# Weight sums of a 7-product FFN moved from GpSimd to VectorE, and the first operations of the attention in another order

## The chip, the cores and the metric

One Trainium2 chip, 8 cores. Each core runs the same program on one of the eight prompts and 16 of the 128 samples, and nothing is exchanged between cores. The metric is the device time of the slowest core in microseconds; lower is better.

## The reference

A decoder step of two layers, width 1024, sequences of 2048, with RMSNorm before and after every sub-layer. Cut to what matters here:

```python
def swiglu(x, w13, w2):                       # D_FF = 2816, in both layers
    a, b = jnp.split(x @ w13, 2, axis=-1)
    return (jax.nn.silu(a) * b) @ w2

# layer 0: mixer A (chunked spatial gating), then swiglu
# layer 1: mixer B (gated linear attention), then swiglu
q, k, v, g_out, r = split(x @ w_in)
log_a = log_sigmoid(r @ w_gate_up + b_gate) / 16
# per head and chunk: b = cumsum(log_a); S = exp(b_last) S + (k exp(b_last - b))^T v
o = rms_norm(o, out_norm_g) * silu(g_out);  y = o @ w_out
x = x + rms_norm(m, norm_g[i, 1]);  h = rms_norm(x, norm_g[i, 2]);  x = x + rms_norm(swiglu(h), norm_g[i, 3])
```

## The kernel before

Every engine has its own program, an order written out by hand (`prog_pe`, `prog_act`, `prog_dve`, `prog_pool`, `prog_sp`), and waits on semaphores that count named steps: `x.then_inc(*sig.up(key))` on one side and `e.wait_ge(*sig.at(key))` on the other. An engine does its program strictly in order, so whatever stands behind a waiting instruction waits too. GpSimd (POOL) computes the powers for the norms (`pout`, `pin`), issues the weight DMAs (`bring`, `bring_pair`) and makes some copies and sums; SP issues the DMAs of rows.

**The first half of the FFN** (`x @ w13`). The 22 column blocks of 128 are taken in pairs `n`; a pair's weights lie in one of three buffers `raw` (16 x 256 per partition, four quarters A11, A12, A21, A22). Pairs below `HEADP` (1 in layer 0, 2 in layer 1) and the last go the plain way (`f_unit`). Pairs `HEADP` to 9 are done by a scheme with seven products in place of eight for a 2x2 block product, over three column groups `g` of 344 and their partners `3 + g`. One `(n, f, g)` is a set `s_`: 28 matmuls of 344 columns, 54 sets in layer 0 and 48 in layer 1. It takes sums of weights (`wsum` and, in place, A12 - A22 and A21 - A11 in `raw`) and sums of activations (`hsum`, five per group, `h_sum`).

Per set PE does `two_alone` (products `m5`, `m4`), then `two_last` of the set before (`a1`, `b2`), then `three_on` (`b1`, `a2`, `m145`). ScalarE copies `m5` and `up` and takes two SiLUs. VectorE does `m4_less_m5` (-> PSUM, wanted by `three_on`), `mul_1` and `mul_2` (the gating), `a2_less_b1` (-> `dif`) and `seed_b2` (-> PSUM, wanted by `two_last`). All of them are `tt`, one helper, line 1405 in the profile; the tiles tell them apart: `ps<-ps,m5s`, `gh<-gh,ps`, `dif<-ps,upb`, `ps<-ps,dif`, `hsum<-hT`.

The five weight sums of the first product pair (`HEADP`) are made by VectorE in the head (`early_sum`), those of all later pairs by GpSimd (`w_sums`, lines 2029 to 2034), behind the DMA issue of the next pair. The `h_sum` of group 2 stand in `f_inner` of VectorE, in sets 1 to 3.

**The second half** (`w2_first`, `w2_tile`, `w2_last`) goes by tiles of 128 rows; the last three tiles, 13 to 15, are done slab by slab of `w2`, and the last tile's part of slab `kg` is the mark `("w2", kg)` for which GpSimd waits before it brings a slab of the attention into the same place. In `prog_pool` the five brings stand ahead of `pout(5, 13)`.

**The attention** has eight pairs of tiles (`for p in range(NPAIR)`) behind a preamble written out by hand. `gate_unit(t)` takes a PSUM bank, `exp_g` and `ln_g` on ScalarE turn it into `Lb`, and that frees the bank. Banks 0 to 3 are handed out in turn by `PB()`: a unit waits until the fourth unit before it has been read. Exp/Ln and SiLU lie in different tables of ScalarE, so each change costs an ACT_TABLE_LOAD; Square and Copy cause none. `out1`, `out2`, `in1` on VectorE and `sq_out`, `sq_in`, `hbc` on ScalarE are the norms of a tile; tiles 13, 14, 15 of the FFN hold PSUM banks 2-3, 4-5 and 0-1 until their `out2`.

Of the kernel before, what the change touches and what calls it, by code (L numbers as in the profile page):

```python
# [89 lines left out]
TAILP = NPR - 1  # L90
# [31 lines left out]
def build_program():  # L122
# [185 lines left out]
    with contextlib.ExitStack() as es:  # L308
# [68 lines left out]
        def prog_pe(e):  # L377
# [250 lines left out]
            def two_alone(li, s_, n, f, g):  # L628
# [4 lines left out]
                if n == HEADP[li]:  # L633
                    e.wait_ge(*v_hs.at(("w", li)))
                else:
                    e.wait_ge(*p_ws.at((li, n)))
# [62 lines left out]
            def w2_last(s_, tl):  # L699
# [26 lines left out]
                for kg in range(2, 6):  # L726
                    for t in tl:
                        part(t, kg)
# [40 lines left out]
            def gate_unit(t):  # L769
                b = take(e, ("g", t), PB(), [(a_exp, ("Lb", t))])  # L770
# [174 lines left out]

            vg_unit(0, "V", 1, [6])
            vg_unit(0, "V", 0, [7])
            r_unit(0, [3])
            vg_unit(1, "V", 0, [2])
            gate_unit(0)  # L950
# [3 lines left out]
            gate_unit(1)  # L954
# [21 lines left out]
            for p in range(NPAIR):  # L976
                a, b_, n0, n1 = 2 * p, 2 * p + 1, 2 * p + 2, 2 * p + 3
                first, more, early = p == 0, p + 1 < NPAIR, p + 2 < NPAIR
                js = SJ.get(p, ())
                at_unit(a)  # L980
# [8 lines left out]
                if more: r_unit(p + 1)  # L989
# [56 lines left out]
        def prog_act(e):  # L1046
# [232 lines left out]

            def s_bf(t):  # L1280
# [37 lines left out]
            sq_out(5, 13)  # L1318
            sq_out(5, 14)
            sq_out(5, 15)  # L1320
            sq_in(5, 13, xof(5, 13))
            sq_in(5, 14, xof(5, 14))
            hbc(5, 13, xof(5, 13), free_hb(5, 13))
            exp_g(0)
            v_copy(1)
            sq_in(5, 15, xof(5, 15))
            ln_g(0)
            v_copy(0)
            exp_E(0)
            hbc(5, 14, xof(5, 14), free_hb(5, 14))  # L1330
            v_copy(2)
            hbc(5, 15, xof(5, 15), free_hb(5, 15))
            exp_g(1)
            ln_g(1)
# [10 lines left out]
            for p in range(NPAIR):  # L1345
# [9 lines left out]
                if not first: hbc(6, a - 2, xof(6, a - 2), free_hb(6, a - 2))  # L1355
                if not first: sq_out(6, a - 1)
# [46 lines left out]
        def prog_dve(e):  # L1403
# [226 lines left out]
            def w_sum(li, k):  # L1630

                n = HEADP[li]
# [4 lines left out]
                if k == 3:  # L1637
                    e.wait_ge(*v_hs.at(("new", li)))
# [265 lines left out]
            v_copy(0)
# [13 lines left out]
            for p in range(NPAIR):  # L1918
                a, b_, n0, n1 = 2 * p, 2 * p + 1, 2 * p + 2, 2 * p + 3
                first, more, early = p == 0, p + 1 < NPAIR, p + 2 < NPAIR  # L1920
                js = SJ.get(p, ())
                at_mask(a)
# [6 lines left out]
                if more: r_copy(p + 1)  # L1929
# [75 lines left out]
        def prog_pool(e):  # L2005
# [18 lines left out]
            def w_sums(li, n):  # L2024

                e.wait_ge(*landed_raw[n % 3].at((li, n)))
                R, W = raw[n % 3], wsum[n % 2]
                A11, A12, A21, A22 = R[:, 0:4, :], R[:, 4:8, :], R[:, 8:12, :], R[:, 12:16, :]
                e.tensor_tensor(out=W[:, 0:4, :], in0=A11, in1=A12, op=ALU.add)
                e.tensor_tensor(out=W[:, 4:8, :], in0=A21, in1=A22, op=ALU.add)  # L2030
                e.tensor_tensor(out=W[:, 8:12, :], in0=A11, in1=A22, op=ALU.add).then_inc(*p_ws.up((li, n, "new")))
                e.wait_ge(*p_ws.at((li, n, "new")))
                e.tensor_tensor(out=A12, in0=A12, in1=A22, op=ALU.subtract)
                e.tensor_tensor(out=A21, in0=A21, in1=A11, op=ALU.subtract).then_inc(*p_ws.up((li, n)))

            def f_weights(li):
# [533 lines left out]
```

## Time and profile before

| what | value |
|---|---|
| time, median of 3 runs | 1626.04 us (1622.8 to 1626.05) |
| the profiled execution's own time | 1623.62 us |
| its span, slowest core (of 1617.8 to 1622.0) | 1622.0 us |
| PE / PEld busy | 1571.9 us (97%) / 917.3 us (57%) |
| VectorE (DVE) busy | 891.6 us (55%), 1639 instructions |
| ScalarE (ACT) busy | 627.4 us (39%) |
| GpSimd (POOL) busy | 417.8 us (26%) |
| mean granted TensorE clock | 0.993 |
| GpSimd's weight sums (lines 2029, 2030, 2031, 2033, 2034), 15 of each | 161.6 us |
| VectorE's weight sums in the two heads, 10 | 6.5 us |

All times in the rows are microseconds from the start of the span. Matmuls are pipelined: the next may start before the end that a row shows, so spacing is read from start to start. A bracket at a row's end is the idle time of the engine before it and what ended it.

### The profile page before, as it was taken

The numbers are of one execution on the slowest core, as the hardware profiler recorded it, in microseconds if no ns is written. First come the engines' busy times: TensorE is split into PE (matmuls) and PEld (weight loads), VectorE is DVE, ScalarE is ACT, GpSimd is POOL, SyncE is SP. The second block draws the span as 40 slices with busy tenths as digits, with TensorE's granted clock in tenths as the row PEclk, the third lists the DMA queues.
The fourth block names the chain that finished last, engine by engine and source line by source line (L and its number), as shares of the span: only waits on it lengthen the run. The fifth ranks groups of instructions, "written<-read, shape, count | busy, mean of one in ns | idle before, by whom it ended". The sixth has DMA issues, their size and how long they took to land.

```text
span 1622.0 us, 32094 instructions; the slowest of 8 cores (1617.8 to 1622.0 us)
## 1 busy us (share of the span) xinstructions
PE 1571.9 (97%) x10356; PEld 917.3 (57%) x10356; DVE 891.6 (55%) x1639; ACT 627.4 (39%) x1234; POOL 417.8 (26%) x451
## 2 busy tenths in 40 slices
PE   8999999999899999999999999998998999999998
PEld 5544665545566666544446566665665666664443
DVE  4787654556766665134435666666666666632232
ACT  4433333444244444133335555555432444421111
POOL 2324200111353550211112223324213535310000
PEclk9999999999999999999999999999999999999999
DMA  9884820335242430974395233348244424256222
GB/s 226 153 116 68 129 55 16 133 140 124 36 51 29 53 43 12 164 165 121 113 171 133 89 113 111 108 115 170 75 86 53 53 27 54 27 100 148 104 106 104
DMA packets 114690, 157.93 MB, mean 97 GB/s; under 512 B 7938, under 2 KB 82980, under 8 KB 114532
## 3 DMA queue, kind: packets, MB, share of 16 engines
q0 software_dynamic: 69536, 55.94, 25.7%
q1 hardware_dynamic: 44848, 99.89, 19.6%
q8 instruction: 92, 1.51, 0.4%
q14 instruction: 66, 0.54, 0.1%
q10 hardware_dynamic: 148, 0.05, 0.0%
HBM read 168.09 MB, written 43.71 MB: 131 GB/s over the span
## 4 chain that ended last, share of the span: by engine, by line
PE 89%; DMA 4%; issue 2%; ACT 2%; DVE 2%; POOL 0%; DVEq 0%; ACTq 0%; POOLq 0%; SPq 0%
PE ps L624 26%; PE ps L562 13%; PE ps L568 13%; PE ps L522 7%; PE ps L428 6%; PE ps L804 6%; PE ps L790 3%; PE ps L614 3%; PE ps L618 3%; DMA slotk<-ffn_w 2%; PE ps L390 2%; PE ps L741 2%; PE ps L710 1%; DMA slotk<-sg_w_in 1%; PE ps L528 1%
## 5 line engine op out<-in xcount | busy, mean ns | idle before, releaser
L2063 POOL TENSOR_TENSOR stat<-stat,mhalf 128x1 f32<-128x1 f32 (+1 forms) x170 | 104.4, 620 | 735.9 <-DVE stat L1417 352.5
L624 PE MATMUL ps<-hsum,raw 128*128 128x344 bf16 x1632 | 275.6, 311 | 12.9 <-DVE ps L1405 12.7
L624 PEld LDWEIGHTS ps<-hsum,raw 128*128 128x128 bf16 x1632 | 159.9, 98 | 94.4 <-issue 15.1
L1405 DVE TENSOR_TENSOR gh<-gh,ps 128x344 bf16<-128x344 bf16 x264 | 126.4, 510 | 118.3 <-PE ps L618 58.4
L624 PE MATMUL ps<-hT,wsum 128*128 128x344 bf16 x816 | 153.2, 310 | 0.5 <-DVE hsum L1405 0.4
L1417 DVE TENSOR_SCALAR stat<-stat 128x1 f32<-128x1 f32 x63 | 9.6, 152 | 260.6 <-ACT hb L1058 240.7
L1058 ACT ACTIVATE hb<-ps 128x1024 bf16<-128x1024 f32 x60 | 61.1, 1018 | 210.9 <-PE ps L568 171.9
L522 PE MATMUL ps<-hT,slot 128*128 128x512 bf16 (+2 forms) x640 | 123.2, 338 | 1.0 <-DVE vg L1556 1.0
L562 PE MATMUL ps<-slotk,gh 128*128 128x512 bf16 x550 | 122.8, 379 | 0.0
L568 PE MATMUL ps<-slotk,gh 128*128 128x512 bf16 x550 | 122.8, 379 | 0.0
L804 PE MATMUL ps<-slot,hT 128*128 128x512 bf16 x512 | 118.5, 379 | 2.1 <-ACT Vt L1254 0.8
L428 PE MATMUL ps<-slotk,hT 128*128 128x512 bf16 x464 | 102.8, 379 | 0.1
L624 PEld LDWEIGHTS ps<-hT,wsum 128*128 128x128 bf16 x816 | 74.2, 98 | 49.1 <-issue 18.4
L1405 DVE TENSOR_TENSOR hT<-ps,vecs 128x1024 bf16<-128x1024 bf16 (+2 forms) x76 | 80.0, 1062 | 35.8 <-PE ps L390 35.6
L2020 POOL DMA_DIRECT2D raw<-ffn_w x44 | 39.5, 902 | 229.6 <-PE ps L624 193.7
L562 PEld LDWEIGHTS ps<-slotk,gh 128*128 128x128 bf16 x550 | 53.6, 98 | 64.9 <-issue 0.4
L568 PEld LDWEIGHTS ps<-slotk,gh 128*128 128x128 bf16 x550 | 53.4, 98 | 62.4
L1405 DVE TENSOR_TENSOR ps<-ps,m5s 128x344 f32<-128x344 f32 x102 | 53.5, 525 | 62.7 <-ACT m5s L1158 62.1
L1173 ACT ACTIVATE gh<-ps 128x344 bf16<-128x344 f32 x102 | 46.6, 457 | 94.1 <-DVE dif L1405 94.1
L522 PEld LDWEIGHTS ps<-hT,slot 128*128 128x128 bf16 x640 | 59.1, 98 | 38.3 <-issue 1.4
L614 PE MATMUL ps<-hT,raw 128*128 128x344 bf16 x480 | 79.8, 309 | 0.4 <-issue 0.3
L618 PE MATMUL ps<-hT,raw 128*128 128x344 bf16 x480 | 79.8, 309 | 0.0
(254 smaller groups left out, 2619.8 us busy)
## 6 DMA issues: line engine op xcount, KB each, us to landing
xb<-xr SPq DMA_DIRECT2D x47, 512.0 KB, 3.7
raw<-ffn_w POOLq DMA_DIRECT2D x44, 512.0 KB, 9.8
xr<-xb SPq DMA_DIRECT2D x42, 512.0 KB, 2.8
slotk<-ffn_w POOLq DMA_DIRECT2D x10, 1024.0 KB, 25.3
Sch<-st_in SPq DMA_DIRECT2D x16, 512.0 KB, 5.2
sts<-Sch SPq DMA_DIRECT2D x16, 512.0 KB, 4.2
xb<-xp SPq DMA_DIRECT2D x15, 512.0 KB, 3.5
yp<-xb SPq DMA_DIRECT2D x15, 512.0 KB, 2.7
```

What stands on the lines that cost most here:

```text
L428: x = e.matmul(ps(b), hT[:, kc, tcols(t)], v_w(nb, kc), start=kc == 0, stop=kc == 7)
L522: x = e.matmul(ps(b + 1, n), W[:, kc, (cc % 4) * 128:(cc % 4) * 128 + 128], hT[:, kc, c0:c0 + n], start=kc == 0, stop=kc == 7)
L562: x = e.matmul(ps(b), act(k), wts(k)[:, 0:512], start=k == 0, stop=k == nk - 1)
L568: x = e.matmul(ps(b + 1), act(k), wts(k)[:, 512:1024], start=k == 0, stop=k == nk - 1)
L614: x = e.matmul(ps(b, NG), R[:, kc, fs], hT[:, kc, gcols(g)], start=kc == 0, stop=kc == 7)
L618: x = e.matmul(ps(b, NG), R[:, 8 + kc, fs], hT[:, kc, gcols(g)], start=kc == 0, stop=kc == 7)
L624: x = e.matmul(ps(b, NG), w[:, k0 + kc, fs], moving(kc), start=first and kc == 0, stop=kc == 3, skip_group_check=not first)
L790: x = e.matmul(ps(b, 256, off=i * 256), slot(W)[:, kc, h * 128:h * 128 + 128], hT[:, kc, p * 256:p * 256 + 256], start=kc == 0, stop=kc == 7)
L804: x = e.matmul(ps(b), hT[:, kc, tcols(t)], slot(W)[:, kc, :], start=kc == 0, stop=kc == 7)
L1058: e.activation(out=junkw[:, :] if last else hb[t % 2][:, :], in_=ps(b, 1024), func=AF.Square, scale=1.0 / 32, accum_out=st(t, 0)).then_inc ...
L1405: return e.tensor_tensor(out=out, in0=a, in1=b, op=op)
L2063: e.tensor_tensor(out=st(t, b, n), in0=st(t, a, n), in1=mhalf[:, 0:n], op=ALU.pow).then_inc(*p_pow.up(key))
```

## The change

The sums of all product pairs are made by VectorE (`w_sum(li, n, k)`), one behind each `a2_less_b1` of five of the six sets of the pair before; GpSimd makes none. Each sum has its own mark, and PE waits for the marks 0, 2 and 4 in `two_alone`, `three_on` and `two_last`. The `h_sum` of group 2 stand one by one behind `m4_less_m5`. In `w2_last` the parts of tiles 13, 14 and 15 are staggered. In the attention, `table_exp` is a small Exp on four columns, whose table load stands where it stands; it comes once at the start and once in each pair but the last. The preamble's first operations stand in another order on four engines, and `r_unit(1)` with `r_copy(1)` is taken to the head of pair 0.

```diff
@@ prog_pe, two_alone / three_on / two_last
-                if n == HEADP[li]:
-                    e.wait_ge(*v_hs.at(("w", li)))
-                else:
-                    e.wait_ge(*p_ws.at((li, n)))
+                e.wait_ge(*v_hs.at(("w", li, n, 0)))
...
+                e.wait_ge(*v_hs.at(("w", li, n, 2)))
                 e.wait_ge(*v_ps.at(("d", li, s_)))
...
+                e.wait_ge(*v_hs.at(("w", li, n, 4)))
                 e.wait_ge(*v_ps.at(("b", li, s_)))
@@ w2_last
-                for kg in range(2, 6):
-                    for t in tl:
-                        part(t, kg)
+                for i, kg in ((0, 2), (0, 3), (1, 2), (1, 3), (0, 4), (2, 2), (1, 4), (0, 5), (2, 3), (1, 5), (2, 4),
+                              (2, 5)):
+                    part(tl[i], kg)
@@ prog_pe, attention
+            r_unit(0, [7])
             vg_unit(0, "V", 1, [6])
-            vg_unit(0, "V", 0, [7])
-            r_unit(0, [3])
-            vg_unit(1, "V", 0, [2])
-            gate_unit(0)
+            gate_unit(0, [3])
+            gate_unit(1, [7])
+            vg_unit(0, "V", 0, [2])
+            vg_unit(1, "V", 0, [4])
             vg_unit(1, "V", 1)
             vg_unit(2, "V", 1)
             cum_unit(0)
-            gate_unit(1)
             vg_unit(2, "V", 0)
             norm_t(5, 13, [6])
             vg_unit(3, "V", 0)
...
+                if first: r_unit(1)
                 at_unit(a)
...
-                if more: r_unit(p + 1)
+                if more and not first: r_unit(p + 1)
@@ prog_act
+            def table_exp(key):
+                e.wait_ge(*a_sq.last())
+                e.activation(out=junkq[:, 0:4], in_=w0q[:, :], func=AF.Exp).then_inc(*a_sq.up(("table", key)))
...
             sq_out(5, 13)
+            table_exp("start")
             sq_out(5, 14)
+            sq_in(5, 13, xof(5, 13))
             sq_out(5, 15)
-            sq_in(5, 13, xof(5, 13))
+            exp_g(0)
+            ln_g(0)
             sq_in(5, 14, xof(5, 14))
+            exp_g(1)
+            v_copy(0)
+            ln_g(1)
             hbc(5, 13, xof(5, 13), free_hb(5, 13))
-            exp_g(0)
             v_copy(1)
+            exp_E(0)
             sq_in(5, 15, xof(5, 15))
-            ln_g(0)
-            v_copy(0)
-            exp_E(0)
+            v_copy(2)
...
+                if more: table_exp(p)
                 if not first: sq_out(6, a - 1)
@@ prog_dve
-            def w_sum(li, k):
+            def w_sum(li, n, k):
...
-                x = tt(o, p, q, op)
-                if k == 2:
-                    x.then_inc(*v_hs.up(("new", li)))
-                if k == 4:
-                    x.then_inc(*v_hs.up(("w", li)))
+                tt(o, p, q, op).then_inc(*v_hs.up(("w", li, n, k)))
@@ prog_dve, f_inner
                 m4_less_m5(li, 0)
+                h_sum(li, 2, 0)
+                h_sum(li, 2, 1)
                 f_mul(li, *head_units(li)[-1])
                 a2_less_b1(li, 0)
                 for s_ in range(1, len(sets)):
                     seed_b2(li, s_ - 1)
                     m4_less_m5(li, s_)
+                    if s_ < 4:
+                        h_sum(li, 2, s_ + 1)
                     mul_1(li, s_ - 1, *sets[s_ - 1])
                     mul_2(li, s_ - 1, *sets[s_ - 1])
-                    if s_ < 4:
-                        for k in ((0, 1), (2, 3), (4,))[s_ - 1]:
-                            h_sum(li, 2, k)
                     a2_less_b1(li, s_)
+                    n, k = HEADP[li] + 1 + s_ // 6, s_ % 6 - 1
+                    if n < TAILP and k >= 0:
+                        w_sum(li, n, k)
@@ prog_dve, attention
             out1(5, 13)
+            out2(5, 13)
             out1(5, 14)
+            in1(5, 13)
             out2(5, 14)
-            out2(5, 13)
+            r_copy(0)
             out1(5, 15)
-            in1(5, 13)
+            v_copy(0)
+            in1(5, 14)
             out2(5, 15)
-            r_copy(0)
+            in1(5, 15)
             v_copy(1)
-            in1(5, 15)
             v_copy(2)
-            in1(5, 14)
-            v_copy(0)
@@ prog_pool
-            def w_sums(li, n):
...
-                    if HEADP[li] < n - 1 < TAILP:
-                        w_sums(li, n - 1)
...
             pout(5, 13)
             pout(5, 14)
+            pin(5, 13)
             pout(5, 15)
-            pin(5, 13)
             pin(5, 14)
```

**VectorE in the first sets of the FFN of layer 0.** Before, from `m4_less_m5(1)` on (`hsum_88` to `_92` are the five sums of the activations):

```order
L1405 TENSOR_TENSOR ps<-ps,m5s_87 128x344 [waits mm,acp]
L1405 TENSOR_TENSOR gh_80<-gh_80,ps 128x344 [waits mm,silu] x2
L1405 TENSOR_TENSOR hsum_88<-hT_43 128x4x344 [waits evict,mm]
L1405 TENSOR_TENSOR hsum_89<-hT_43 128x4x344
L1405 TENSOR_TENSOR dif_94<-ps,upb_93 128x344 [waits mm,acp]
L1405 TENSOR_TENSOR ps<-ps,dif_94 128x344 [waits mm,psums]
```

Now, from the same `m4_less_m5(1)` on (`raw_83` holds the weights of pair 2):

```order
L1411 TENSOR_TENSOR ps<-ps,m5s_87 128x344 [waits mm,acp]
L1411 TENSOR_TENSOR hsum_90<-hT_43 128x4x344
L1411 TENSOR_TENSOR gh_80<-gh_80,ps 128x344 [waits mm,silu] x2
L1411 TENSOR_TENSOR dif_94<-ps,upb_93 128x344 [waits mm,acp]
L1411 TENSOR_TENSOR wsum_84<-raw_83 128x1024 [waits landed_raw2]
L1411 TENSOR_TENSOR ps<-ps,dif_94 128x344 [waits mm,psums]
```

The sums of activations have moved ahead of the two `gh` products, and a weight sum has come between `dif` and the `seed_b2` that reads it; the latter recurs in five of six sets up to the last pair but one.

**PE from the last slabs of `w2` into the attention.** Before (`slotk_60` to `_62` and `_56` are slabs 2 to 5 of `w2`, `slot_45` and `_46` the weights of V):

```order
L710 MATMUL ps<-slotk_60,gh_80 128x512 x24
L710 MATMUL ps<-slotk_61,gh_80 128x512 x24
L710 MATMUL ps<-slotk_62,gh_80 128x512 x24
L710 MATMUL ps<-slotk_56,gh_80 128x512 x12
L804 MATMUL ps<-slot_46,hT_43 128x512 x8
L804 MATMUL ps<-slot_45,hT_43 128x512 x8
L765 MATMUL ps<-hT_43,Wr_175 32x256 x8
L804 MATMUL ps<-slot_45,hT_43 128x512 x8
L772 MATMUL ps<-Wg_174,rT_157 128x512
```

Now, the last six parts of `w2` and what follows:

```order
L709 MATMUL ps<-slotk_62,gh_80 128x512 x8
L709 MATMUL ps<-slotk_56,gh_80 128x512 x4
L709 MATMUL ps<-slotk_61,gh_80 128x512 x8
L709 MATMUL ps<-slotk_56,gh_80 128x512 x4
L709 MATMUL ps<-slotk_62,gh_80 128x512 x8
L709 MATMUL ps<-slotk_56,gh_80 128x512 x4
L764 MATMUL ps<-hT_43,Wr_175 32x256 x8
L803 MATMUL ps<-slot_46,hT_43 128x512 x8
L771 MATMUL ps<-Wg_174,rT_157 128x512 x2
L803 MATMUL ps<-slot_45,hT_43 128x512 x16
```

Tile 15's part of slab 4 (`slotk_62`) is now followed by four matmuls of `w2` where twelve followed it; `r_unit` has come ahead of the first `vg_unit`, and both gates stand behind one `vg_unit` where three and `r_unit` stood ahead of the first.

**ScalarE in a pair of the attention.** One piece of the difference (`hb_66<-xb_63` is `hbc`, `hb_67<-ps` is `sq_out`, `ps<-ps` is `exp_g`):

```order
-L1079 ACTIVATE hb_66<-xb_63,stat_75 128x1024
+L1287 ACTIVATE Sbf_148<-Sst_147 128x1024
+L1079 ACTIVATE hb_66<-xb_63,stat_75 128x1024
+L1282 ACTIVATE junkq_68<-w0q_76 128x4
 L1058 ACTIVATE hb_67,stat_75<-ps 128x1024
 L1227 ACTIVATE ps<-ps 128x512
```

The small Exp stands ahead of `sq_out`; nothing else moves.

## Rows read from the trace of the kernel before

**Rows 1.** PE's waits: engine, line, releaser, us in total, times, longest

```profile
PE ps L624 <- DVE ps L1405: 12.7, 3, 6.4
...
PE ps L390 <- ACT Lb L1234: 4.3, 6, 0.8
...
PE ps L846 <- ACT Lb L1234: 2.3, 5, 0.7
...
PE ps L772 <- DVE rT L1759: 1.5, 2, 0.8
```

**Rows 2.** Windows: us; busy (x) of PE, PEld, DVE, ACT, POOL; PEclk; DMA

```profile
512.60:618.60 106.00, 105.91 (x720) 68.67 (x721) 64.54 (x129) 46.62 (x103) 49.90 (x29) 1.00 0.34 41
...
1122.00:1126.00 4.00, 1.99 (x24) 1.48 (x25) 3.23 (x6) 3.85 (x13) 0.00 (x0) 0.84 1.23 251
...
1126.00:1132.00 6.00, 6.00 (x18) 2.18 (x17) 3.47 (x9) 1.50 (x4) 2.82 (x5) 0.54 1.21 248
```

**Rows 3.** Timeline of PE, layer 0: start us, us, operation, [idle before]

```profile
418.79 0.75 PE L624 MATMUL ps<-hT,wsum 128*128 128x344 bf16 x4
...
430.59 2.45 PE L624 MATMUL ps<-hsum,raw 128*128 128x344 bf16 x8 [6.37 <-DVE ps L1405]
...
444.46 0.75 PE L624 MATMUL ps<-hT,wsum 128*128 128x344 bf16 x4
```

**Rows 4.** Timeline of PE, FFN of layer 1

```profile
1229.54 0.75 PE L624 MATMUL ps<-hT,wsum 128*128 128x344 bf16 x4
...
1254.45 0.75 PE L624 MATMUL ps<-hT,wsum 128*128 128x344 bf16 x4
```

**Rows 5.** Timeline of DVE, FFN of layer 0

```profile
422.21 7.19 DVE L1405 TENSOR_TENSOR hsum<-hT 128x1376 bf16<-128x1376 bf16 x2
...
429.92 0.53 DVE L1405 TENSOR_TENSOR ps<-ps,dif 128x344 f32<-128x344 f32 x1
...
433.65 1.66 DVE L1405 TENSOR_TENSOR hsum<-hT 128x1376 bf16<-128x1376 bf16 x2
```

**Rows 6.** Timeline of POOL, the same place

```profile
426.09 2.57 POOL L2033 TENSOR_TENSOR raw<-raw 128x1024 bf16<-128x1024 bf16 x1
```

**Rows 7.** Timeline of DVE in an undisturbed product set

```profile
514.13 0.52 DVE L1405 TENSOR_TENSOR dif<-ps,upb 128x344 f32<-128x344 f32 x1 [0.53 <-ACT upb L1164]
514.75 0.53 DVE L1405 TENSOR_TENSOR ps<-ps,dif 128x344 f32<-128x344 f32 x1
```

**Rows 8.** Timeline of PE in the same set

```profile
514.96 1.91 PE L624 MATMUL ps<-hsum,raw 128*128 128x344 bf16 x12
...
516.71 0.75 PE L624 MATMUL ps<-hT,wsum 128*128 128x344 bf16 x4
```

**Rows 9.** Timeline of DVE at its own sums in the head of layer 0

```profile
403.96 0.68 DVE L1405 TENSOR_TENSOR wsum<-raw 128x1024 bf16<-128x1024 bf16 x1
404.56 0.50 DVE L1405 TENSOR_TENSOR gh<-gh,ps 128x344 bf16<-128x344 bf16 x1
```

**Rows 10.** Timeline of ACT in pair 2 of the attention

```profile
962.94 1.02 ACT L1058 ACTIVATE hb<-ps 128x1024 bf16<-128x1024 f32 x1 [2.92 <-PE ps L568]
...
964.07 1.28 ACT L1227 ACT_TABLE_LOAD   x1
```

**Rows 11.** Timeline of ACT at the end of the first FFN

```profile
835.91 1.02 ACT L1058 ACTIVATE junkw<-ps 128x1024 bf16<-128x1024 f32 x1 [20.76 <-PE ps L710]
```

**Rows 12.** Timeline of POOL at the same place

```profile
835.69 0.74 POOL L2014 DMA_DIRECT2D slotk<-gla_w_out  x1 [4.57 <-PE ps L710]
...
837.44 0.56 POOL L2063 TENSOR_TENSOR stat<-stat,mhalf 128x1 f32<-128x1 f32 x1 [1.01 <-DVE stat L1417]
```

**Rows 13.** Timeline of DVE at the same place

```profile
839.78 2.48 DVE L1430 SCALAR_TENSOR_TENSOR xb<-ps,stat,xb 128x1024 f32<-128x1024 f32 x2
```

**Rows 14.** Timeline of PE, start of the attention

```profile
842.72 0.40 PE L765 MATMUL ps<-hT,Wr 128*32 128x256 bf16 x8 [1.78 <-DVE xb L1430]
...
856.95 1.89 PE L804 MATMUL ps<-slot,hT 128*128 128x512 bf16 x8
```

More of the change, by code:

```diff
@@ L767, in r_unit, with gate_unit @@
                 x.then_inc(*mm.up(("r", p)))
-            def gate_unit(t):
-                b = take(e, ("g", t), PB(), [(a_exp, ("Lb", t))])
+            def gate_unit(t, banks=None):
+                b = take(e, ("g", t), banks or PB(), [(a_exp, ("Lb", t))])
                 e.wait_ge(*v_cp.at(("r", t // 2)))
@@ L1318, in prog_act @@
             sq_out(5, 13)
+            table_exp("start")
             sq_out(5, 14)
+            sq_in(5, 13, xof(5, 13))
             sq_out(5, 15)
-            sq_in(5, 13, xof(5, 13))
+            exp_g(0)
+            ln_g(0)
             sq_in(5, 14, xof(5, 14))
+            exp_g(1)
+            v_copy(0)
+            ln_g(1)
             hbc(5, 13, xof(5, 13), free_hb(5, 13))
-            exp_g(0)
             v_copy(1)
+            exp_E(0)
             sq_in(5, 15, xof(5, 15))
-            ln_g(0)
-            v_copy(0)
-            exp_E(0)
+            v_copy(2)
             hbc(5, 14, xof(5, 14), free_hb(5, 14))
-            v_copy(2)
             hbc(5, 15, xof(5, 15), free_hb(5, 15))
-            exp_g(1)
-            ln_g(1)
             v_copy(3)
@@ L1628, in f_mul @@
                 tt(o, o, ps(bank["fb", li, f, g], NG), ALU.mult).then_inc(*v_mul.up(("f", li, f, g)))
-            def w_sum(li, k):
-                n = HEADP[li]
+            def w_sum(li, n, k):
                 R, W = raw[n % 3], wsum[n % 2]
@@ L1637, in w_sum @@
                 if k == 3:
-                    e.wait_ge(*v_hs.at(("new", li)))
+                    e.wait_ge(*v_hs.at(("w", li, n, 2)))
                 o, p, q, op = ((W[:, 0:4, :], A11, A12, ALU.add), (W[:, 4:8, :], A21, A22, ALU.add),
@@ L1715, in early_sum @@
                 if 5 <= i < 10:
-                    w_sum(li, i - 5)
+                    w_sum(li, HEADP[li], i - 5)
                 else:
@@ L1921, in prog_dve @@
                 js = SJ.get(p, ())
+                if first: r_copy(1)
                 at_mask(a)
@@ L1928, in prog_dve @@
                 head1(a)
-                if more: r_copy(p + 1)
+                if more and not first: r_copy(p + 1)
                 if len(js) > 0: ss_upd(js[0])
@@ L2022, in bring_pair @@
                         *landed_raw[n % 3].up((li, n) if h else (li, n, "a"), 16))
-            def w_sums(li, n):
[L2026 to L2034, printed above, removed]
             def f_weights(li):
```

## The prediction

> **What bounds the kernel now.** I read four views, in this order. First PE's waits: TensorE waits seldom, and what it waits for comes in two families, VectorE in the FFN (12.7 us in three waits) and ScalarE's `Lb` in the attention (4.3 and 2.3 us) [rows 1]. Then the windows: in a stretch of 106 us of the FFN, PE is busy for 105.91 at full granted clock with 720 matmuls, 0.147 us each, so PE sets the end there, and every stall of PE is added to the end [rows 2]. Then the timelines of the places of the waits, and last those of an undisturbed stretch, to see how much slack VectorE has when PE does not wait. A product set is 28 matmuls, 28 x 0.147 = 4.12 us.
>
> **What is removed: GpSimd's sums beside VectorE's.** Between the `m5` of set 1 and that of set 5 of layer 0 there are 25.67 us (418.79 to 444.46), where four sets take 16.48: 9.2 lost [rows 3]. In layer 1 it is 24.91, 8.4 lost [rows 4]. The reader is to see why: two `h_sum` take 7.19 us where two others take 1.66 [rows 5], while GpSimd adds in SBUF [rows 6]; `a2_less_b1` and `seed_b2` queue behind them, PE stands for 6.37 us, and its next eight matmuls take 2.45 us, twice what eight take at full clock [rows 3, 5]. With no GpSimd sum left, and with the five `h_sum` of group 2 laid one by one behind `m4_less_m5`, where VectorE is idle for 41.5 of 106 us, 1.6 a set [rows 2], I take all of it: 9.2 + 8.4 = **17.6 us gained**. Low bound 15, if a late `h_sum` (0.83 each by 1.66 / 2) still costs PE something.
>
> **What is added: 75 sums on VectorE.** Eight pairs in layer 0, seven in layer 1, five sums each. On average there is room, since a sum takes 0.6 of those 1.6 us; but the average is not what counts. The new sum stands between `a2_less_b1(s)` and `seed_b2(s)`, and `two_last(s)` on PE waits for the seed. In the steady stretch `dif` starts at 514.13, the seed at 514.75, ending at 515.28 [rows 7]. PE starts 0.14 after a seed ends when it waits for one (429.92 + 0.53 = 430.45, PE at 430.59) [rows 3, 5], so the seed serves PE from 515.42. PE wants it after `m4`, the first four of the twelve matmuls that begin at 514.96, a third of their 1.75 us later: 515.54 [rows 8]. The slack is 0.12 us. A sum lasts 0.68, and what is behind it in the queue starts 0.60 after it [rows 9]; that is 0.08 before its end, and taken likewise the sum starts 0.44 behind `dif`. So the seed would start at 1.04 instead of 0.62: 0.42 late, and PE stalls 0.42 - 0.12 = 0.30. The stall comes anew in each such set, since all that follows moves with PE: 75 x 0.30 = **22.5 us lost**. Bounds: 0.42 each if there is no slack (31.5), and 0.18 if there is twice the slack (13.5). Some sets have no slack already: PE's mean spacing is 0.1471 [rows 2], but 12 matmuls without any wait take 1.75 (514.96 to 516.71), 0.1458 each [rows 8]; 28 x 0.0013 = 0.04 us a set is stall today, in which a delay of VectorE counts in full. For one set in five I take 0.42: 15 x 0.12 = 1.8 more. The FFN as a whole: -17.6 + 22.5 + 1.8 = **+6.7**. The two further waits of PE in each set are for sums done one set to one pair earlier; GpSimd's own use of the pair 2 and pair 3 weights at once shows that they have landed. They cost nothing, and if they cost 0.02 each, 204 x 0.02 = 4.
>
> **The early table load.** In a pair ScalarE loads the table for 1.28 us right behind `sq_out`, and before that it stood idle for 2.92 us [rows 10]. `table_exp` puts the load into that idle time; `exp_g`, `ln_g` and the banks that they free come 1.28 earlier. Pairs 1 to 5 lose 2.3 + 4.3 - 0.8 (one wait of the six is pair 6's) = 5.8 us to those banks [rows 1], 1.16 each, less than 1.28: **-5.8**; at worst -4.8, where the second gate's own matmul keeps `ln_g` 0.2 late. In pair 6 the stalls are longer, so the whole 1.28 comes back: **-1.3**. Behind them the granted clock is 0.54 for 6 us [rows 2]: 5.5 us at 1.2 instead of 2.4 GHz, 2.8 lost. PE was busy for 1.99 of the 4 us before it fell; with 1.3 less of idle time I expect that it doesn't fall: **-2.8** (bound 0). The row shows 1.30 us from the load's start to the exponential. The Trainium skill ("ScalarE: Activation LUTs", What ACT_TABLE_LOAD costs) has some 1.28 us for the load and 1.38 more of drain; by it another 1.4 would come back in pair 6, and the total below would be -3.5. The row has a duration for the same thing, so it is used.
>
> **The start of the attention.** `w2_last` now ends tile 13 first, but GpSimd brings the last slab only after tile 15's share of slab 4, and its power for tile 13 is queued behind that. Eight matmuls of 512 columns (1.89 us with their tail, some 1.73 without) [rows 14] now stand before this share that stood behind it. So the issue moves from 835.69 to 837.4, and the power from 837.44 to 838.1 [rows 12]: later, not earlier. Forward from there, with VectorE's 1.23 for a product with `gb` and 1.24 for an `out2` (2.48 for two) [rows 13] and ScalarE's 1.02 for a square [rows 11], 1.2 with the short read of its sum behind it: `out2(13)` ends at 840.0, `out1(14)` at 841.3, `sq_in(13)` at 841.3, `in1(13)`, `out2(14)` at 842.8, `r_copy(0)` at 843.2. PE has had `r_unit` and one `vg_unit` until 839.4 and stands until 843.35, 3.9 us; before, it stood 1.78 here [rows 14] and twice 0.8 later. Then `out2(15)` holds bank 0 for 0.6, and `v_copy(1)`, now behind `in1(15)` and so behind `exp_E(0)`, holds it for 1.4 before `vg_unit(3, "V", 0)`. `vg_unit(0, "G", 0)`, at 856.95 before, comes at 858.8: **+1.8** (bounds 0 and, with the clock lost in the gap, +4). In pair 0 `r_unit(1)` and `r_copy(1)` are ahead of their use, and PE's 0.8 for `rT` goes, one of the two waits of 1.5 [rows 1]: **-0.7** (0 to -1.4, with the next wait).
>
> **The sum.** +6.7 - 5.8 - 1.3 - 2.8 + 1.8 - 0.7 = -2.1 us. Against the profiled execution (span 1622.0, its own time 1623.6) that is 1621.5; the median shown is 1626.04, 2.4 above that execution, so I forecast 1624. About 0.2%, 3.25 us, is what a measurement of this kernel can tell from no change: this is inside it.
>
> **The rivals.**
> - *No slack before the seed: slower.* The place is the same, VectorE between `a2_less_b1` and `seed_b2`. At 0.42 a sum the FFN comes to -17.6 + 31.5 = +13.9, the whole to +5.1, and with the clock lost in the first gap and kept low in pair 6 to +10: 1631 to 1636. The sum is +3.25 from 0.39 us a sum on. For it: sets that have no slack today. Against it: the 0.12 read above. Chance 0.20.
> - *The clock of the FFN.* The trace lowers the clock when PE is idle for half of 4 us [rows 2]; here it would idle 0.3 in 4.4. If it fell for a tenth of the 75 sets, 7 x 4.12 = 29 us more, 1653. Chance 0.02. The Trainium skill ("Perfetto Trace Analysis", Matmul Optimizations) says that TensorE's power follows its use, so that matmuls should run back to back; that speaks against 75 bubbles. By it this rival is what comes; no row shows the clock fall at a gap so short.
> - *Cheaper sums: faster.* Below 0.31 us a sum, all in all, the kernel is faster by over 0.2%. With 0.26 the FFN is -17.6 + 19.5 = +1.9, and with the attention as above the whole is -6.9: 1619. Chance 0.27. For it: the attention's gains rest on waits that the profile names, and the loss at its start is my own chain of ten steps. Against it: the sets without slack.
> - *The sums are hidden altogether.* Then the change is -17.6 - 8.8 = -26, 1600. It takes a slack of 0.42, and the rows above have 0.12 [rows 7, 8]. Chance 0.06.
> - *Nothing of what is promised comes:* no, since GpSimd's sums are gone from the program; the shortest form of it is the forecast.
>
> **How the numbers follow.** No measurable change 0.45; faster 0.33 (0.27 + 0.06); slower 0.22 (0.20 + 0.02). The likeliest alone has 1623 to 1629. The range over the cases leaves out the hidden sums and the fallen clock, and reaches the middle of the slower case: 1614 to 1634.
>
> **What would show it.** In the profile after: no wait of PE over 1 us in the FFN's first sets; GpSimd without 128x1024 sums; VectorE's `wsum` and `raw` at 0.68 us, 85 in all; PE waiting for VectorE's `ps` about 75 times, 0.1 to 0.4 us each, and product sets of 4.4 us instead of 4.12, with the sixth of each pair still 4.1; in pairs 1 to 5 no wait for `Lb` over 0.3; a gap of about 4 us behind the first `vg_unit`; full clock in pair 6. Wrong it would be if the seed isn't late by 0.42, if the stall differs from 0.30 (each 0.05 is 3.8 us), or if PE's first gap in the attention is short.

## The result and the profile after

The changed kernel takes 1628.18 us (median of 18 runs; lowest 1627.23), the kernel before beside it 1625.35 (18 runs; lowest 1622.8). The ratio is **1.0020, 95% interval 1.0012 to 1.0029**: it is slower by about 0.2%, some 3.3 us, and the interval leaves "no difference" out. The prediction had -2.1 us and a ratio of 0.9987. Some executions of every kernel are slow, with a lowered clock on one die: the medians given here include them, the ratios and their intervals do not.

The slowest core is core 2 now (span 1625.7; core 6 and 1622.0 before). Lines have moved: L1405 is L1411, L765 is L764, L772 is L771, L804 is L803. This is PE's list of waits, which answers to [rows 1]:

```profile
PE ps L771 <- DVE rT L1764: 4.1, 1, 4.1
...
PE ps L803 <- issue: 2.2, 10, 0.3
PE ps L624 <- DVE ps L1411: 1.7, 5, 0.5
PE ps L562 <- DVE ogT L1411: 1.7, 1, 1.7
PE ps L923 <- POOL Snb L2214: 1.5, 1, 1.5
...
PE ps L915 <- DVE oacc L1411: 1.1, 1, 1.1
```

Both families of [rows 1] are gone, the 12.7 us in the FFN and all the waits for `Lb`. New names stand in their place: `rT` for 4.1 us, `issue`, `ogT`, `Snb`, `oacc`. The 75 small stalls in the FFN hardly show in this list (1.7 us), because a wait that ends within a matmul's modelled tail is not idle time. They are read from the timeline of a product set. VectorE, then PE, in layer 0:

```profile
427.38 0.52 DVE L1411 TENSOR_TENSOR dif<-ps,upb 128x344 f32<-128x344 f32 x1 [0.33 <-ACT upb L1164]
427.81 0.68 DVE L1411 TENSOR_TENSOR wsum<-raw 128x1024 bf16<-128x1024 bf16 x1
428.41 0.52 DVE L1411 TENSOR_TENSOR ps<-ps,dif 128x344 f32<-128x344 f32 x1
```

```profile
427.62 0.75 PE L624 MATMUL ps<-hT,wsum 128*128 128x344 bf16 x4
428.21 2.20 PE L624 MATMUL ps<-hsum,raw 128*128 128x344 bf16 x12
430.24 0.75 PE L624 MATMUL ps<-hT,wsum 128*128 128x344 bf16 x4
...
431.99 0.75 PE L624 MATMUL ps<-hT,wsum 128*128 128x344 bf16 x4
```

The seed starts 1.03 behind `dif` (0.62 in [rows 7]), and from the twelve matmuls to the next group it is 2.03 (1.75 in [rows 8]): PE stalls 0.28 in this set, and the set takes 4.37.

**Where the time went.** The table takes, in the trace before and in the other one, the start of the same group of PE's matmuls, subtracts on each of the eight cores, and gives the median over the cores of what each stretch adds. "Only" columns are experiments below.

| stretch (us in the trace before) | predicted | after | e1 FFN only | e2 attention only | e3 table only | e4 sum behind the seed | e7 power earlier |
|---|---|---|---|---|---|---|---|
| to the first set of layer 0 (413) | 0 | +0.1 | 0.0 | -0.4 | +0.3 | +0.3 | +0.4 |
| first four sets (413 to 440) | -9.2 and sums | -8.5 | -8.3 | +0.1 | +0.1 | -8.6 | -8.6 |
| rest of FFN, layer 0 (to 695) | sums | +10.5 | +10.6 | 0.0 | -0.6 | +0.4 | +0.5 |
| start of the attention (to 860) | +1.8 | +3.5 | +0.1 | +3.8 | 0.0 | +3.5 | -0.3 |
| pair 0 (to 912) | -0.7 | -0.9 | -0.5 | -0.8 | +0.6 | -0.2 | -1.1 |
| pairs 1 to 5 (to 1107) | -5.8 | -2.3 | 0.0 | -2.1 | -2.4 | -2.4 | -2.5 |
| pair 6 and the clock (to 1142) | -4.1 | +0.7 | +1.0 | +1.3 | +0.5 | +0.5 | +0.7 |
| first sets of layer 1 (to 1252) | -8.4 and sums | -8.0 | -7.8 | 0.0 | +0.4 | -8.4 | -8.0 |
| rest of layer 1 (to the end) | sums | +9.1 | +8.5 | +0.1 | +0.4 | +0.7 | +0.4 |
| all | -2.1 | +4.3 | +3.6 | +2.0 | -0.7 | -14.1 | -18.7 |

The clock is part of what the first sets give back. Between the `m5` of set 1 and of set 5 the granted clock was 0.87 before on all eight cores, and 0.86 in layer 1; after it is 1.00 in both. That is 0.13 x 25.67 and 0.14 x 24.91, some 3.4 us of the 8 in each layer.

The FFN comes to +3.1 (-8.5 + 10.5 - 8.0 + 9.1) where +6.7 was predicted, the attention to +1.0 (3.5 - 0.9 - 2.3 + 0.7) where -8.8 was.

**The start of the attention**, GpSimd and then PE:

```profile
839.79 0.74 POOL L2020 DMA_DIRECT2D slotk<-gla_w_out  x1 [1.98 <-PE ps L709]
840.54 0.57 POOL L2055 TENSOR_TENSOR stat<-stat,mhalf 128x1 f32<-128x1 f32 x1
```

```profile
839.79 0.40 PE L764 MATMUL ps<-hT,Wr 128*32 128x256 bf16 x8
...
846.10 0.78 PE L771 MATMUL ps<-Wg,rT 128*128 128x512 bf16 x2 [4.08 <-DVE rT L1764]
846.67 8.63 PE L803 MATMUL ps<-slot,hT 128*128 128x512 bf16 x32
```

The wait is as predicted, 4.08 for 3.9, and so is its cause: the load of the last slab, and the power behind it. What comes next is not: 32 matmuls take 8.63 us, where eight without their tail take 1.73, so 6.9. The windows say why (columns as in [rows 2]), and this for the slowest core:

```profile
842.00:848.00 6.00, 1.92 (x7) 0.71 (x7) 5.46 (x9) 3.60 (x7) 1.64 (x3) 0.87 1.08 174
848.00:856.00 8.00, 8.00 (x37) 3.56 (x36) 1.44 (x2) 4.35 (x8) 0.55 (x1) 0.89 1.07 220
```

PE stood from 842.0 to 846.1; behind that the granted clock fell from 2.4 to 1.2 GHz for part of the stretch. 0.13 x 6 + 0.11 x 8 = 1.7 us are lost here; over 842 to 856 seven cores show 0.88 (1.7 us) and one 0.76, where all eight showed 1.00 before. The waits themselves cost 3.5 - 1.7 = 1.8.

**A pair.** In pair 1 PE, and VectorE beside it, after the change:

```profile
933.54 0.61 PE L390 MATMUL ps<-ident,og 128*128 128x128 bf16 x8
934.37 1.89 PE L803 MATMUL ps<-slot,hT 128*128 128x512 bf16 x8 [0.22 <-issue]
...
936.67 0.59 PE L803 MATMUL ps<-slot,hT 128*128 128x512 bf16 x2 [0.19 <-issue]
```

```profile
934.71 1.28 DVE L1436 SCALAR_TENSOR_TENSOR xb<-ps,stat,xb 128x1024 f32<-128x1024 f32 x1
935.90 0.41 DVE L1411 TENSOR_TENSOR oacc<-oacc,ps 128x256 f32<-128x256 f32 x1
```

On the same core before:

```profile
930.08 0.61 PE L390 MATMUL ps<-ident,og 128*128 128x128 bf16 x8 [0.71 <-ACT Lb L1234]
930.78 1.67 PE L804 MATMUL ps<-slot,hT 128*128 128x512 bf16 x7
...
932.51 1.89 PE L804 MATMUL ps<-slot,hT 128*128 128x512 bf16 x8
```

The wait for `Lb` of 0.71 stood ahead of the transposes, and the two V units followed 0.70 and 2.43 us behind their start. Now the transposes don't wait, and the V units are 0.83 and 3.13 us behind: 0.70 us of the gain is spent again within 3 us. The second V unit takes the bank that `oacc` frees; that sum ends at 936.31, behind `out2` of another tile (`xb`, 1.28 us).

### The profile page after: what moved, and what is told of

Read it like the earlier page. It is cut to its first block, busy times and chain, and to the rows that moved or that the text cites. A ratio compares the mean times of both kernels' runs of the same rounds, so it can differ in the third digit from the quotient of the medians.

```text
span 1625.7 us, 32315 instructions; the slowest of 8 cores (1622.3 to 1625.7 us)
## 1 busy us (share of the span) xinstructions
PE 1581.3 (97%) x10356; PEld 912.6 (56%) x10356; DVE 919.5 (57%) x1714; ACT 629.6 (39%) x1242; POOL 257.0 (16%) x376
## 4 chain that ended last, share of the span: by engine, by line
PE 88%; DMA 6%; issue 3%; DVE 2%; ACT 1%; POOL 1%; DVEq 0%; POOLq 0%; ACTq 0%
PE ps L624 26%; PE ps L562 12%; PE ps L568 12%; PE ps L522 7%; PE ps L803 7%; PE ps L428 6%; DMA slotk<-ffn_w 4%; PE ps L789 3%; PE ps L614 2%; PE ps L618 2%; PE ps L390 2%; DMA slotk<-sg_w_in 1%; PE ps L709 1%; PE ps L528 1%; PE ps L821 1%
## 5 line engine op out<-in xcount | busy, mean ns | idle before, releaser
L624 PE MATMUL ps<-hsum,raw 128*128 128x344 bf16 x1632 | 283.6, 309 | 8.8 <-DVE ps L1411 1.7
L624 PEld LDWEIGHTS ps<-hsum,raw 128*128 128x128 bf16 x1632 | 154.1, 97 | 104.7 <-issue 33.3
L1411 DVE TENSOR_TENSOR gh<-gh,ps 128x344 bf16<-128x344 bf16 x264 | 126.4, 510 | 130.8 <-PE ps L624 71.2
L803 PE MATMUL ps<-slot,hT 128*128 128x512 bf16 x512 | 119.7, 383 | 4.5 <-issue 2.2
L1411 DVE TENSOR_TENSOR hT<-ps,vecs 128x1024 bf16<-128x1024 bf16 (+2 forms) x76 | 80.0, 1062 | 33.7 <-PE ps L390 33.7
L803 PEld LDWEIGHTS ps<-slot,hT 128*128 128x128 bf16 x512 | 49.1, 98 | 58.9 <-issue 9.4
```

The source lines that it names most:

```text
L624: x = e.matmul(ps(b, NG), w[:, k0 + kc, fs], moving(kc), start=first and kc == 0, stop=kc == 3, skip_group_check=not first)
L803: x = e.matmul(ps(b), hT[:, kc, tcols(t)], slot(W)[:, kc, :], start=kc == 0, stop=kc == 7)
L1411: return e.tensor_tensor(out=out, in0=a, in1=b, op=op)
```

## The experiments

All ratios are against the kernel before, run in turn on the same chip, with 95% intervals.

**e1: the FFN part alone** (`w_sum`, `h_sum`, PE's finer waits; nothing of the attention).

> The kernel before with the FFN part of the change alone: the 75 sums on VectorE, the five h_sum one by one, the finer waits of PE. The theory read from the two traces: the first sets of each layer give 8.4 and 8.0 us back, the sums cost PE 0.27 us each (75 x 0.27 = 20.3), so this kernel is some 3 to 4 us slower than before, 1.002 of its time. The prediction's own sum has +6.7 us (1.004). The rival that the FFN is neutral and all the loss is in the attention has 0, within 1 us.

Measured: 1626.61, ratio 1.0015 (1.0005 to 1.0024), so +2.4 us; by the table +3.6, of which 3.0 in the FFN. The FFN part is slower, by less than predicted.

**e2: the attention part alone.**

> The kernel before with the attention part alone: w2_last in its new order, the new preamble on all engines, r_unit(1) early, the early table loads. The prediction has -8.8 us. The theory read from the traces has about +1: start +3.5 (1.8 of waits and 1.7 of a lowered clock behind the 4 us gap), pair 0 -0.9, pairs 1 to 5 -2.3, pair 6 +0.7. It should be within 2 us of the kernel before, and not 8.8 faster.

Measured: 1624.84, ratio 1.0027 (0.9997 to 1.0056): the interval is wide, since one execution of 1648.11 counts in it, and by the median it is +1.2 us. By the table it is +2.0. Of the -8.8 nothing came. The start loses 3.8 with nothing changed in the FFN, so that loss is the attention's own.

**e3: the table load in the pairs alone.**

```diff
+                if more: table_exp(p)
                 if not first: sq_out(6, a - 1)
```

> The kernel before with the early table load in the pairs alone, the start of the attention and the FFN left. The prediction has -5.8 in pairs 1 to 5, -1.3 in pair 6, -2.8 from the clock: -9.9. The theory read from the traces has some -0.46 a pair, since the unit of V two places behind the gates now waits for VectorE, which has out2 ahead of the oacc sum: -2.3 in pairs 1 to 5, nothing in pair 6, so -1 to -3. In its trace the second V unit of a pair begins about 0.36 us after oacc ends.

Measured: 1622.69, ratio 0.9988 (0.9978 to 0.9998), -2 us; pairs 1 to 5 give -2.4, 0.48 each, not 1.16. PE and VectorE in pair 1:

```profile
932.51 0.39 PE L779 MATMUL ps<-LT,Lb 128*128 128x128 bf16 x4
932.94 1.89 PE L804 MATMUL ps<-slot,hT 128*128 128x512 bf16 x8
```

```profile
930.98 1.28 DVE L1435 SCALAR_TENSOR_TENSOR xb<-ps,stat,xb 128x1024 f32<-128x1024 f32 x1
932.17 0.41 DVE L1410 TENSOR_TENSOR oacc<-oacc,ps 128x256 f32<-128x256 f32 x1
```

`oacc` ends at 932.58 and the V unit starts 0.36 later, as expected. The four matmuls ahead of it take 0.22 when nothing holds their successor; here it is 0.43.

**e4: the sums behind the seed.**

```diff
                     seed_b2(li, s_ - 1)
+                    n, k = HEADP[li] + 1 + s_ // 6, s_ % 6 - 1
+                    if n < TAILP and k >= 0:
+                        w_sum(li, n, k)
                     m4_less_m5(li, s_)
...
                     a2_less_b1(li, s_)
-                    n, k = HEADP[li] + 1 + s_ // 6, s_ % 6 - 1
-                    if n < TAILP and k >= 0:
-                        w_sum(li, n, k)
```

> The changed kernel with one line moved: each sum stands between seed_b2 and m4_less_m5 of VectorE, not between a2_less_b1 and seed_b2. VectorE is idle there for 0.60 us (515.28 to 515.88) and what is behind a sum starts 0.60 after it. If the place is what costs (my theory), product sets are back to 4.08 and the kernel is some 20 us faster than the changed one, about 1608, 17 below before. If it is VectorE's load as such, or the reads of SBUF by the sums slowing PE or the other engines (rival), little comes back: 1620 or more.

Measured: **1609.45, ratio 0.9912** (0.9898 to 0.9926). VectorE does the same work; the place of one line is worth 1628.18 - 1609.45 = 18.7 us by the medians, 18.4 by the table and 17.5 by the two ratios.

```profile
428.60 0.53 DVE L1411 TENSOR_TENSOR ps<-ps,dif 128x344 f32<-128x344 f32 x1
429.04 0.68 DVE L1411 TENSOR_TENSOR wsum<-raw 128x1024 bf16<-128x1024 bf16 x1
429.90 0.53 DVE L1411 TENSOR_TENSOR ps<-ps,m5s 128x344 f32<-128x344 f32 x1 [0.19 <-ACT m5s L1158]
```

The seed is 0.62 behind `dif` (427.98) again, and behind the sum VectorE still waits 0.19 us for ScalarE's `m5s`: the sum lies in a wait. The load of VectorE as such costs little: the later stretches of the two FFNs are 0.4 and 0.7 us longer than before.

**e9: three quarters of each sum stay, a quarter goes behind the seed.**

```diff
-                        w_sum(li, n, k)
+                        w_sum(li, n, k, slice(0, 3))
...
                     seed_b2(li, s_ - 1)
+                        w_sum(li, n, k, slice(3, 4))
```

> The changed kernel with each of the 75 sums cut in two: three quarters of it stay between a2_less_b1 and seed_b2, the last quarter comes behind the seed. If the stall is lateness of the seed less a fixed slack (theory), three quarters make it 0.28 late, and with the slack of 0.14 that the changed kernel's 0.28 of stall against 0.42 of lateness leaves, PE stalls 0.14 a set: half of the 20 us comes back, the kernel is 9 to 11 us faster than the changed one, about 1618. If any instruction in that place costs the same (rival), it stays at 1628; if there is no slack, 1621.

Measured: 1619.14, ratio 0.9966 (0.9952 to 0.9979). By the ratios that is 8.8 us less than the changed kernel and 8.8 more than e4: half of the loss came back, as the theory has it.

```profile
428.30 0.55 DVE L1411 TENSOR_TENSOR wsum<-raw 128x768 bf16<-128x768 bf16 x1
428.76 0.52 DVE L1411 TENSOR_TENSOR ps<-ps,dif 128x344 f32<-128x344 f32 x1
```

The seed is 0.89 behind `dif` (427.87), 0.27 late, against 0.41 late with the whole sum. From the `m5` of one set to the next, median of the eight cores, most sets with a sum take 4.08 us in e4, 4.23 in e9 and 4.36 in the changed kernel. So PE stalls 0.15 and 0.28 where the seed is 0.27 and 0.41 late: lateness less a fixed slack of 0.12 to 0.13 us fits both.

**e8: the five `h_sum` one by one, GpSimd's sums kept.**

```diff
+                    if s_ < 4:
+                        h_sum(li, 2, s_ + 1)
                     mul_1(li, s_ - 1, *sets[s_ - 1])
                     mul_2(li, s_ - 1, *sets[s_ - 1])
-                    if s_ < 4:
-                        for k in ((0, 1), (2, 3), (4,))[s_ - 1]:
-                            h_sum(li, 2, k)
```

> The kernel before with the five h_sum of group 2 laid one by one as in the change, and GpSimd's sums kept. If contention of the two engines' SBUF adds is the cause (theory), each h_sum still takes 2 to 3.6 us instead of 0.83 where GpSimd adds, and most of the 8.4 us in the first sets of each layer stays: 0 to -5 for the two layers. If the laying in pairs is the cause (rival), 12 or more of the 17 us come back, about 1611.

Measured: 1622.56, ratio 0.9984 (0.9975 to 0.9994); the first sets give 1.8 and 1.6 us (medians of the cores) of some 17. VectorE and GpSimd in layer 0:

```profile
421.32 5.96 DVE L1405 TENSOR_TENSOR hsum<-hT 128x1376 bf16<-128x1376 bf16 x1
...
431.80 0.86 DVE L1405 TENSOR_TENSOR hsum<-hT 128x1376 bf16<-128x1376 bf16 x1
```

```profile
420.26 2.14 POOL L2030 TENSOR_TENSOR wsum<-raw 128x1024 bf16<-128x1024 bf16 x1
422.34 2.12 POOL L2031 TENSOR_TENSOR wsum<-raw 128x1024 bf16<-128x1024 bf16 x1
424.42 2.11 POOL L2032 TENSOR_TENSOR wsum<-raw 128x1024 bf16<-128x1024 bf16 x1
```

So the laying in pairs is not the cause and the contention is, but not in the form expected. It isn't that each `h_sum` is two to four times slower: one of them takes 5.96 us, and another 0.86. The long one begins in GpSimd's first sum and ends at 427.28, 0.75 behind the end of the third (426.53), which is about the time of an `h_sum` itself: it stood still until GpSimd's train of three was over, while these three lost nothing (2.11 to 2.14 each). It is so on all eight cores in layer 0 and on seven in layer 1 (5.62 to 5.96). On core 2 in layer 1 VectorE got in behind the first sum:

```profile
1228.50 1.83 DVE L1405 TENSOR_TENSOR hsum<-hT 128x1376 bf16<-128x1376 bf16 x1
```

```profile
1229.57 2.74 POOL L2031 TENSOR_TENSOR wsum<-raw 128x1024 bf16<-128x1024 bf16 x1
```

There the clock stayed at 1.00, GpSimd's second sum took 0.6 us more, and the first sets gave 6.4 us back. The Trainium skill ("SBUF — State Buffer", SBUF: two separate sides) calls the port pair that VectorE and GpSimd share "an exclusive lock, not a bandwidth split"; the trace agrees, with 5.96 against 0.86 us, and shows that VectorE mostly did not come in between three GpSimd instructions that followed each other closely.

**e5: `oacc` ahead of `out2`, with the table load, on the kernel before.**

```diff
-                if not first: out2(6, a - 1)
                 if len(js) > 0: so_add(js[0])
+                if not first: out2(6, a - 1)
```

> The kernel before with the early table load in the pairs, and with VectorE's short oacc sum ahead of out2(6, a - 1), which took 1.28 us in front of it. If VectorE's queue is what took the gain of the table load (my theory), the second V unit of pairs 1 to 5 comes 0.36 us earlier: about -0.8 a pair in place of the -0.44 of the table load alone, -4 in the five pairs. If the issue of waits by PE's own sequencer is what holds the unit (rival), the gain stays at -0.44 a pair.

Measured: 1620.53, ratio 0.9975 (0.9964 to 0.9986). The five pairs give -4.0, 0.80 each.

```profile
930.92 0.41 DVE L1410 TENSOR_TENSOR oacc<-oacc,ps 128x256 f32<-128x256 f32 x1
931.25 1.28 DVE L1435 SCALAR_TENSOR_TENSOR xb<-ps,stat,xb 128x1024 f32<-128x1024 f32 x1
```

```profile
930.73 1.89 PE L804 MATMUL ps<-slot,hT 128*128 128x512 bf16 x8 [0.37 <-issue]
932.46 0.39 PE L779 MATMUL ps<-LT,Lb 128*128 128x128 bf16 x4
932.68 1.67 PE L804 MATMUL ps<-slot,hT 128*128 128x512 bf16 x7
```

The second V unit follows the `L779` group by 0.22, without a wait. The first one still has 0.37 in front of it.

**e6: and `Snb` ahead of a power on GpSimd.**

```diff
+                if len(js) > 0: s_nb(js[0])
                 if not first: pout(6, a - 1)
-                if len(js) > 0: s_nb(js[0])
```

> As the one with oacc first, and on GpSimd the cast of Snb ahead of the power of tile a - 1, which waits for that tile's square on ScalarE. Theory: in pair 6 PE's 1.45 us for Snb goes, and with oacc first the 1.1 us for oacc too, so pair 6 gains up to 2 us and may keep the clock (another 1.7). Rival: behind them ogT is late anyway, and pair 6 gains under 0.5. In pairs 1 to 5 nothing changes against oacc first.

Measured: 1620.91, ratio 0.9979 (0.9969 to 0.9989), the same as e5. PE in pair 6:

```profile
1114.57 0.29 PE L924 MATMUL ps<-Snb,Qm 128*32 128x256 bf16 x4 [0.60 <-ACT Lb L1234]
1115.70 0.61 PE L390 MATMUL ps<-ident,og 128*128 128x128 bf16 x8 [0.83 <-ACT Lb L1234]
...
1119.11 0.58 PE L779 MATMUL ps<-LT,Lb 128*128 128x128 bf16 x4 [2.06 <-DVE ogT L1410]
```

In e5 the first of these rows waited 1.46 us for `Snb`, and the last one 2.05 for `ogT`. Without the waits for `Snb` and `oacc`, `Lb` and `ogT` come last. In pair 6 no V unit is left to cover for any of them (`early` is false), so the rival was right: a wait taken away there is replaced by the next.

**e7: the power of tile 13 ahead of the last two slab loads**, on e4.

```diff
                         for kg in range(5):
+                            if kg == 3:
+                                pout(5, 13)
                             e.wait_ge(*mm.at(("w2", kg)))
                             bring(GK + kg)
```

> The changed kernel with the sums behind the seed, and on GpSimd the power of tile 13 of site 5 ahead of the two last slab loads of w2_last, not behind them. Theory: the load that waits for the last share of w2 holds the power back to 840.5, PE stands 4.08 us and the clock falls (1.7 us more). With the power at about 836.3 the gap is 1 to 2 us, the clock stays, and the first G unit comes 3 to 4 us earlier than in the same kernel without it: 1605 to 1606.5 against 1609.45. Rival (the new order of the preamble is what costs): under 1 us comes back.

Measured: **1604.83, ratio 0.9880** (0.9866 to 0.9893), 4.6 us less than e4.

```profile
825.12 0.56 POOL L2055 TENSOR_TENSOR stat<-stat,mhalf 128x1 f32<-128x1 f32 x1 [2.69 <-DVE stat L1423]
```

```profile
828.55 0.40 PE L764 MATMUL ps<-hT,Wr 128*32 128x256 bf16 x8
...
831.95 0.61 PE L771 MATMUL ps<-Wg,rT 128*128 128x512 bf16 x2 [1.16 <-DVE rT L1764]
```

The power stands ahead of PE's `r` unit by 3.4 us, not behind it by 0.75; the gap is 1.16 instead of 4.08, and the clock is 1.00 from 830 to 845 on all cores. The order of the preamble was not what cost.

**e10: e7 with `oacc` first; e11: e10 without the table load in pair 0.**

```diff
-                if more: table_exp(p)
+                if more and not first: table_exp(p)
```

> The kernel with the sums behind the seed and the power of tile 13 ahead of the last slab loads, and also VectorE's oacc sum ahead of out2 in the pairs. As this gave 0.27 a pair on the kernel before, 1.3 to 1.9 us for pairs 1 to 5: about 1603, 0.987 of before. Rival: with the other parts in, PE waits elsewhere and nothing comes: 1604.8.

> As the one with start and oacc, without the early table load in pair 0, where the table load alone made the stretch 0.6 us longer. Theory: 0.4 to 0.6 us less than that kernel. Rival: with r_unit(1) early the load in pair 0 is harmless or of use, and it is the same or 0.5 slower.

Measured: e10 1603.26, ratio 0.9869 (0.9853 to 0.9884), with -0.3 to -0.5 in each of the pairs 1 to 5 against e7. e11 1602.54, ratio 0.9867 (0.9851 to 0.9883): the intervals are the same, and pair 0 moves by 0.05 in the traces. With `r_unit(1)` early the load in pair 0 costs nothing that shows; the rival holds.

**e12: PE waits for the bank last.**

```diff
-                b = take(e, (which, t, j), banks or PB(), [fr])
                 slab(W)
                 e.wait_ge(*v_ev.at((5, t)))
+                b = take(e, (which, t, j), banks or PB(), [fr])
```

> As the one without the table load in pair 0, and in each V and G unit PE waits for the slab and for hT first and for its bank last. Where the bank's release is what comes last, two waits long fulfilled stand behind it now; the queue's own records show some 0.07 us for one. Theory: the start of such a V unit after VectorE's release goes from 0.36 to about 0.22 us, some 0.3 us a pair, 1 to 2 us in all. Rival: the time from release to start is the same 0.36.

Measured: **1601.77, ratio 0.9861** (0.9845 to 0.9877), the fastest of all; against e11 the timing alone doesn't separate them. The traces do: pairs 1 to 5 are shorter by 0.21 to 0.27 us each. The same V unit in pair 1, in e11:

```profile
919.31 1.46 PE L803 MATMUL ps<-slot,hT 128*128 128x512 bf16 x6 [0.43 <-issue]
```

and in e12:

```profile
919.47 1.24 PE L803 MATMUL ps<-slot,hT 128*128 128x512 bf16 x5 [0.22 <-issue]
```

The gap is half as long. This unit's bank is freed by VectorE's second `Sst`, which ends at 918.74 in e11 and 919.10 in e12, so PE starts 0.57 behind it and then 0.36. The records of PE's queue in e11 have the wait for the bank at 918.78, and those for the slab and for `hT` 0.106 us apart behind it. What was expected of the size (from 0.36 to 0.22) was off; the saving is 0.21 for two waits.

## Why the prediction was wrong, step by step

**What failed first: "Pairs 1 to 5 lose 5.8 us to those banks, 1.16 each: -5.8".** The waits for `Lb` went, all of them. But 2.3 came back, not 5.8 (e3, the table load alone: 2.4). The step took a wait's length for its worth and never asked what VectorE would be late with once PE came 1.16 earlier, which is just what the prediction did ask in the FFN. While PE stood before the transposes, VectorE had gone through `Sst`, `out2` and `oacc`, and PE's own queue had passed its waits. e5 returns 0.32 a pair (0.80 for 0.48) from the order of two VectorE operations, e12 0.21 to 0.27 from the order of three waits. These two are 0.55 of the missing 0.68; what the rest is stays open.

**The clock, twice.** "Behind pair 6 I expect that it doesn't fall: -2.8" failed. In the window from 1120 to 1138 the granted clock is 0.81 on the slowest core after as before; on all eight, two cores had 0.81 and six 0.91 before, and four have 0.81 and four 0.91 after. PE of the slowest core is busy there for 14.58 of 18 us, and for 14.16 before: the idle time hardly shrank, since other waits filled it. The size was off too: 2.8 was read from one core and part of the low stretch. 0.81 is 3.4 us lost, and the 0.91 of most cores is 1.6. And at the start the clock fell where it had been full, by 1.7 us on seven of eight cores. The prediction had this only in its bound ("with the clock lost in the gap, +4"), though it forecast a gap of 3.9 us with its own chain and had [rows 2] beside it, where the clock falls within a stretch of 4 us in which PE stands idle for two. The likeliest value should have been the +3.5 that came.

**The `-1.3` of pair 6** failed for the reason of the pairs: `Snb`, `oacc` and `ogT` came last, and e6 shows that behind the first two there is the third. The stretch wanders by 1 us from trace to trace with the clock, even where only the FFN changed (e1, +1.0), so +0.7 is only "nothing gained".

**The start's chain** held: a gap of 3.9 forecast, 4.08 measured; +1.8 without the clock, 1.8 measured. Its reason held as well (e7). **Pair 0**: -0.7 forecast, -0.9 measured.

**The FFN.** "15 to 17.6 us gained": with the sums out of the way (e4) the two first stretches give 8.6 + 8.4 = 17.0, some 6.8 of it by the clock, and e8 shows that the contention is the reason. "0.42 late, 0.12 slack, 0.30 each, 22.5": the lateness was 0.41, the stall in an ordinary set 0.28 and the slack by e9 0.12 to 0.13. Over all sets the stall was 0.23 to 0.25 (17.5 to 18.7 by 75). The term of 1.8 for sets without slack had the wrong sign: in layer 0 the sets that took 4.16 before (median of the cores), with a small stall of their own, take some 4.36 like the others, so the new stall takes the place of the old one rather than adding to it. So the FFN cost 3 us and not 6.7, and this hid part of the attention's miss. The two further waits a set cost 1.1 us in all at most: e4 has them too, and that is what its later stretches have over the kernel before.

In sum: 3.6 us too much for the FFN, and 9.8 too little for the attention: 3.5 in pairs 1 to 5, 4.8 in pair 6 and the clock behind it, 1.7 by the clock at the start, less 0.2 in pair 0. Of the rivals none was the one that came. "No slack" forecast slower, by another mechanism than the one that made it so: the lowered clock in the first gap, which it names as an extra, is there, but its 0.42 a sum is not.

## What to carry to other kernels

A wait that is read in a profile is worth its length only if everything queued behind it on the other engines is already done; before it goes into a sum, follow each engine that ran ahead during it. Where an operation stands in an in-order queue can matter more than whether it is there: 75 sums cost some 18 us in front of the seed and at most 1.1 behind it. A bubble of several microseconds on TensorE is to be priced with the slow matmuls behind it (here 4.08 us of gap and another 1.7).

## What the runs showed that I had not expected

- VectorE's addition of two SBUF tensors, started while GpSimd adds in SBUF, stood until a train of three GpSimd additions was over: 5.6 to 5.96 us for 0.86, in 15 of 16 cases (e8). In the other it got in behind the first and took 1.83. VectorE's operations with a PSUM operand kept their 0.5 us beside the same trains.
- Waits on PE that have long been fulfilled are not free when they stand behind the one that is fulfilled last: two of them cost 0.21 us (e12), and PE's list of waits has them as `issue`. While PE stands for something else they are hidden, so removing that stall uncovers them.
- The best version here is the change with the sums behind the seed, the power of tile 13 ahead of two loads, `oacc` ahead of `out2`, no early load in pair 0 and the bank waited for last: 1601.77 us, 0.9861 of before.
